# Tile 0's norms between the last retrieval layer and the second mixer moved into blocks 8 to 11, with its first two in-projection tiles inside the layer's loop and their weights loaded there, once

**Profile.** One profiled execution on the slowest core, in us unless ns is written; L12 is line 12 of the kernel. 1 busy time (PEld: TensorE's weight loads), 2 busy tenths in 40 slices (PEclk: granted clock), 3 DMA queues, 4 the chain that ended last, 5 costly groups with the idle time before them and its releaser, 6 DMA issues.

```text
span 2350.0 us, 25585 instructions
## 1 busy us (share of the span) xinstructions
PE 1799.8 (77%) x9657; PEld 768.5 (33%) x9657; DVE 1162.3 (49%) x2865; ACT 645.8 (27%) x1813; POOL 589.4 (25%) x516
## 2 busy tenths in 40 slices
PE   7999776656555567776555555569989999999998
PEld 3455442111111125442111111114445544444443
DVE  2335766676767556766676767554534311111111
ACT  2242333332333322333332333332432210000001
POOL 0001444444444431354444444430000000000000
PEclk9999998677778889997887778779999999999999
DMA  9596999999999987999999999996313399999996
GB/s 392 224 425 266 408 420 420 419 420 418 417 407 420 410 345 316 412 420 420 420 420 420 416 417 421 416 387 256 117 57 144 152 410 427 427 428 426 428 427 263
DMA packets 98217, 861.19 MB, mean 366 GB/s; under 512 B 11406, under 2 KB 11534, under 8 KB 12844
## 3 DMA queue, kind: packets, MB, share of 16 engines
q0 software_dynamic: 73728, 536.90, 55.3%
q1 hardware_dynamic: 24364, 322.62, 33.0%
HBM read 858.44 MB, written 1.05 MB: 366 GB/s over the span
## 4 chain that ended last, share of the span: by engine, by line
PE 45%; DMA 36%; DVE 8%; ACT 5%; issue 3%; POOL 3%; SPq 0%; POOLq 0%; DVEq 0%; ACTq 0%
DMA arena<-in_experts,arena 28%; PE bank L2021 12%; PE bank L2711 9%; PE bank L2359 8%; DMA ring<-in_experts,arena 5%; PE bank L2757 5%; DVE arena L1484 3%; PE bank L2721 2%; POOL arena L701 2%; PE bank L2125 2%; ACT arena L908 2%; PE bank L2137 1%; DMA arena<-in_w_up 1%; PE bank L2654 1%; ACT arena L903 1%
## 5 line engine op out<-in xcount | busy, mean ns | idle before, releaser
L2359 PE MATMUL bank<-arena 64*64 64x512 f32 x2080 | 342.5, 788 | 258.7 <-ACT arena L908 258.5
L2359 PE MATMUL bank<-ring,arena 64*64 64x512 f32 x2016 | 335.8, 796 | 227.9 <-ACT arena L908 227.6
L701 POOL DMA_INDIRECT arena<-in_experts,arena x260 | 300.3, 1155 | 655.9 <-PE bank L2359 347.2
L1484 DVE SCALAR_TENSOR_TENSOR arena<-arena,h 128x1024 f32<-128x1024 f32 x260 | 320.3, 1232 | 225.6 <-DMA arena<-in_experts,arena 224.0
L1484 DVE SCALAR_TENSOR_TENSOR ring<-ring,h 128x1024 f32<-128x1024 f32 x252 | 310.0, 1230 | 210.1 <-DMA ring<-in_experts,arena 209.4
L701 POOL DMA_INDIRECT ring<-in_experts,arena x252 | 288.9, 1146 | 318.3 <-PE bank L2359 275.7
L899 ACT ACTIVATE arena<-arena 128x2 f32<-128x2 f32 x256 | 52.1, 203 | 851.8 <-DVE arena L1484 466.5
L2359 PEld LDWEIGHTS bank<-arena 64*64 64x64 f32 x2080 | 80.9, 161 | 485.9 <-ACT arena L908 373.2
L2359 PEld LDWEIGHTS bank<-ring,arena 64*64 64x64 f32 x2016 | 79.6, 164 | 465.2 <-ACT arena L908 359.7
L2711 PE MATMUL bank<-ring,arena 128*64 128x512 f32 x768 | 223.5, 593 | 1.7 <-ACT arena L1101 1.2
L908 ACT ACTIVATE arena<-const,arena 128x128 f32<-128x128 f32 x512 | 177.6, 394 | 8.4
(11 more groups left out here) (430 smaller groups left out, 1829.6 us busy)
## 6 DMA issues: line engine op xcount, KB each, us to landing
ring<-in_w_gate SPq DMA_DIRECT2D x32, 2048.0 KB, 14.8
ring<-in_mod_w SPq DMA_DIRECT2D x20, 2048.0 KB, 11.5
arena<-in_w_up SPq DMA_DIRECT2D x16, 2048.0 KB, 20.9
arena<-in_w_down SPq DMA_DIRECT2D x16, 2048.0 KB, 15.9
ring<-in_w_up SPq DMA_DIRECT2D x16, 2048.0 KB, 16.3
ring<-in_w_down SPq DMA_DIRECT2D x16, 2048.0 KB, 11.5
ring<-in_w_in SPq DMA_DIRECT2D x9, 2048.0 KB, 7.3
ring<-in_peer_w_q SPq DMA_DIRECT2D x8, 2048.0 KB, 12.9
```

The source lines that it names most:

```text
L701: pool.indirect_dma_start(out=gslot(l, n), out_offset=None, in_=a["experts"], in_offset=bass.IndirectOffsetOnAxis(ap=idx_all[:, t, at:at + ...
L1484: ins = v.scalar_tensor_tensor(out=row, in0=row, scalar=1.0, in1=h[:, t], op0=ALU.mult, op1=ALU.mult, accum_out=act[:, t, HEAD * hh + k:HE ...
L2359: ins = pe.matmul(bank[2 * t + r][out_rows, :], diag[own_rows, PER * (j % 2) + k, own_rows], row[own_rows, 512 * c:512 * c + 512], start=j ...
```

**Timings so far.**

| | us |
|---|---|
| median of 3 runs | 2351.18 (2349.12 to 2351.82) |
| the profiled execution | 2351.76 |
| its span | 2350.0 |
| PE busy | 1799.8 (77%) |
| DVE busy | 1162.3 (49%) |
| ACT busy | 645.8 (27%) |
| POOL busy | 589.4 (25%) |

**Computes.**

```python
x = first_block(...)            # two layers; each ends in a retrieval layer:
    h2 = rms_norm(x, norm2_g[l]) * (1 + sc2) + sh2
    x = x + g2 * peer_ffn(h2, w_q[l], sub_keys[l], down[l], up[l])
...
return rms_norm(x, final_g)     # "nf1" in the kernel

def peer_ffn(h, ...):           # per token: 8 heads x 16 experts picked by top-k
    u = down[idx]; act = gelu(u . x); v = up[idx]
    return sum(gate * act * v)

def second_block(x, ...):
    z = rms_norm_2(x, g_mix) @ w_in      # "nmix", then 4904 output columns
    ...                                   # attention, linear attention, output projection, a mixture of experts
```

**Patch.** Four things change, all in layer 1 and what follows it.

- **Loads.** Stream "in2" becomes "in2_pre": the same two chunks, in the same two ring slots, but SP issues them ahead of its wait for the last gather. They now wait only for the query weights' last uses (`pq`), inside layer 1, and stay in their slots until the in-projection of tile 1 is done with them.
- **Norms of tile 0.** `add_experts(0)` of layer 1 moves to pick 10 of block 8, "nf1" to block 9 with its scale at pick 14, "nmix" to block 10 and its scale to pick 1 of block 11; the transposes to group (11,2), followed by PE's wait for ACT's copies. The row gains that the scales read move to PE group (8,3) and ACT groups (9,0) to (9,3), and from `gvec` to the place of tile 0's scores (`row_gains`), since `gvec` holds tile 1's scores until block 13. Two late modulation totals come two blocks earlier (`TOTALS`).
- **In-projection of tile 0.** The entries (1,0) and (0,0) are cut into four parts of two matmuls (`z_part`), one after each of the groups 108, 110, ... 122; ACT's copies follow two groups behind. They use PSUM banks 4 and 5, as before.
- **After the loop** PE starts with tile 1's transposes, then (1,1) and (0,1).

```diff
+Z_PRE = (1, 0)
+Z_KEPT = Z_PRE[-2:]
+Z_PARTS = 4 * len(Z_PRE)
+Z_PART_AT = {}
+for _n in range(Z_PARTS):
+    Z_PART_AT.setdefault(108 + (122 - 108) * _n // (Z_PARTS - 1), []).append((_n // 4, _n % 4))
...
-TOTALS = [{SHADOW + 1 + c: c for c in range(10)}, {SHADOW + 3: 10, SHADOW + 4: 11}]
+TOTALS = [{SHADOW + 1 + c: c for c in range(10)}, {SHADOW + 1: 10, SHADOW + 2: 11}]
...
+            load_weights("in2_pre", len(Z_PRE))
             wait_gathered(sp, 1, PICKS * NT - 1)
-            load_weights("in2", 2)
             load_weights("in2_third", 1)
...
+                    if l and g == 9 and i < 4:
+                        row_gain_out(i)
+                    if l and (g, i) == (9, 1):
+                        act_.wait_ge(S["x_peer"], NT + 1)
+                        tile_sum(x, h, 0)
+                    if l and (g, i) == (9, 5):
+                        tile_root("nf1", 0)
...
+                    if l and (g, i) == (11, 3):
                         tile_turned_out("tmix", 0)
+                    if l:
+                        for n, part in Z_PART_AT.get(j - 2, ()):
+                            if part == 3:
+                                z_out(Z_TILES[n])
...
-                        if l and (g, k) == (BLOCKS - 1, 5):
-                            tile_gained("nmix", 0, h, gvec[:, 0])
+                        if l and (g, k) == (8, 10):
+                            add_experts(0)
+                        if l and (g, k) == (9, 6):
+                            tile_mean("nf1", 0)
+                        if l and (g, k) == (9, 14):
+                            v.wait_ge(S["row_gain_ev"], 4)
+                            tile_gained("nf1", 0, x, row_gains[:, 1])
+                        if l and (g, k) == (10, 8):
+                            tile_mean("nmix", 0)
+                        if l and (g, k) == (11, 1):
+                            tile_gained("nmix", 0, h, row_gains[:, 0])
...
+            def z_part(n, part):
+                c, t = Z_TILES[n]
+                i = z_load(c, t)
+                if part == 0:
+                    wait_weight(pe, i)
...
+                for q in (2 * part, 2 * part + 1):
+                    ins = pe.matmul(bank[Z_BANK[n]][:, 0:ZC[c][1]], tile(hT[:, q], t), slot(i)[:, q], start=q == 0, stop=q == KT - 1,
+                                    skip_group_check=True)
+                if part == 3:
+                    ins.then_inc(S["pin2"], 1)
...
-                    if l and (g, i) == (BLOCKS - 1, 6):
+                    if l and (g, i) == (11, 2):
                         pe.wait_ge(S["normed"], normed("nmix", 1))
                         tile_transposes(h, 0)
+                        pe.wait_ge(S["turned_ev"], turned("tmix", 2))
+                    if l:
+                        for n, part in Z_PART_AT.get(j, ()):
+                            z_part(n, part)
...
-            z_tiles(0, 1)
             pe.wait_ge(S["normed"], normed("nmix", 2))
             tile_transposes(h, 1)
             pe.wait_ge(S["turned_ev"], turned("tmix", 4))
-            z_tiles(2, 3)
+            z_tiles((1, 1), (0, 1))
```

More of the change, by code:

```diff
@@ L86, with z_tile_to @@
 Z_ORDER = (1, 0, 2, 3, 4, 5, 6, 7, 8, 9)
-Z_TILES = [(1, 0), (0, 0), (1, 1), (0, 1)] + [(c, t) for c in Z_ORDER[2:] for t in range(NT)]
-Z_BANK = (4, 5, 6, 7, 4, 5, 6, 7) + 8 * (6,) + (4, 5, 2, 3)
+Z_PRE = (1, 0)
+Z_KEPT = Z_PRE[-2:]
+Z_TILES = [(c, 0) for c in Z_PRE] + [(c, 1) for c in Z_KEPT]
+Z_TILES += [(c, t) for c in Z_ORDER[2:] for t in range(NT) if t or c not in Z_PRE]
+Z_LATER = {0: (7, 7), 1: (6, 6), 2: (4, 5), 3: (6, 7), 4: (6, 6), 5: (6, 6), 6: (6, 6), 7: (6, 6), 8: (4, 5), 9: (2, 3)}
+Z_BANK = [4 + n % 2 if n < len(Z_PRE) else Z_LATER[c][t] for n, (c, t) in enumerate(Z_TILES)]
+Z_PARTS = 4 * len(Z_PRE)
+Z_PART_AT = {}
+for _n in range(Z_PARTS):
+    Z_PART_AT.setdefault(108 + (122 - 108) * _n // (Z_PARTS - 1), []).append((_n // 4, _n % 4))
 def z_tiles_to(c):
-    return Z_TILES.index((c, NT - 1)) + 1
+    return z_tile_to(c, NT - 1)
+def z_tile_to(c, t):
+    return Z_TILES.index((c, t)) + 1
 def rooted(tag, t):
@@ L449, in row_load, with z_load @@
             return wat["rows"] + r if r < 15 else wat["row_last"]
-        def z_load(c):
+        def z_load(c, t):
+            if c in Z_KEPT or (t == 0 and c in Z_PRE):
+                return wat["in2_pre"] + Z_PRE.index(c)
             i = Z_ORDER.index(c)
-            for tag, first in (("in2_last", 8), ("in2_fill", 3), ("in2_third", 2), ("in2", 0)):
+            for tag, first in (("in2_last", 8), ("in2_fill", 3), ("in2_third", 2)):
                 if i >= first:
@@ L833, in _, with z_out @@
             transposes_out("tcat")
+            def z_out(*tiles):
+                for c, t in tiles:
+                    n = Z_TILES.index((c, t))
+                    c0, width = ZC[c]
+                    act_.wait_ge(S["pin2"], n + 1)
+                    act_.activation(z[:, t, c0:c0 + width], bank[Z_BANK[n]][:, 0:width], ACT.Copy).then_inc(S["pin2_ev"], 1)
             def peer(l):
@@ L955, in _ @@
             peer(1)
+            for j in (GROUPS, GROUPS + 1):
+                for n, part in Z_PART_AT.get(j - 2, ()):
+                    if part == 3:
+                        z_out(Z_TILES[n])
             act_.wait_ge(S["x_peer"], 2 * NT)
@@ L1553, in peer @@
                     down(g)
-                    if g == 9:
+                    if l == 0 and g == 9:
                         add_experts(0)
@@ L2277, in pool_bands, with z_tiles @@
                         ins.then_inc(S["operands"], 1)
+            def z_part(n, part):
[3 more added lines that the diff above has]
+                    wait_weight(pe, i)
+                    earlier = [m for m in range(n) if Z_BANK[m] == Z_BANK[n]]
+                    if earlier:
+                        pe.wait_ge(S["pin2_ev"], earlier[-1] + 1)
+                for q in (2 * part, 2 * part + 1):
+                    ins = pe.matmul(bank[Z_BANK[n]][:, 0:ZC[c][1]], tile(hT[:, q], t), slot(i)[:, q], start=q == 0, stop=q == KT - 1,
+                                    skip_group_check=True)
+                if part == 3:
+                    ins.then_inc(S["pin2"], 1)
+            def z_tiles(*tiles):
+                for c, t in tiles:
+                    for part in range(4):
+                        z_part(Z_TILES.index((c, t)), part)
             def peer(l):
@@ L2404, in _ @@
             peer(1)
[L2406 to L2415, removed]
-                    accumulate(bank[Z_BANK[n]][:, 0:ZC[c][1]], [(tile(hT[:, q], t), slot(i)[:, q]) for q in range(KT)]).then_inc(
-                        S["pin2"], 1)
-            pe.wait_ge(S["turned_ev"], turned("tmix", 2))
-            pe.wait_ge(S["mod_ev"], 8 + 12)
-            z_tiles(0, 1)
             pe.wait_ge(S["normed"], normed("nmix", 2))
```

110 lines of the change are left out of this document (47 added, 63 removed).

**Estimate beforehand.** The prediction took layer 1 to be bound by DMA bytes. Loads +10.0, tail -4.0, clock +1.7 and moved work 0 gave +7.7 us on 2351.18, so 2358.9 us, with a range of 2353 to 2364.

**Effect.** New time over old: 1.0036, so close to no change.

The changed kernel takes 2359.0 us (median of 6 runs, 2357.3 to 2361.39), the kernel before beside it 2350.61 us (6 runs, 2349.12 to 2351.82). The ratio is 1.0036, with a 95% interval of 1.0023 to 1.0049: slower by 8.4 us, and the slowest run of the kernel before is faster than the fastest run of the changed one. The forecast was 2358.9. The profiled execution of the changed kernel took 2358.79 us with a span of 2357.0 us and a mean granted clock of 0.885; before it was 2351.76, 2350.0 and 0.891.

What follows compares the result with a forecast made beforehand.

Steps and rivals of the forecast that it cites:

- What bounds layer 1: Retrieval layer 1: limited by DMA bytes at a share of 1.01, about 420 GB/s; no engine is the limit.
- The loads, +10.0: Layer 1: two 2048 KB chunks push back gathers byte for byte, 5.05 us each; +10.0 us taken.
- Tile 0's work leaves the tail, -4.0: End of layer 1: tile 1's transposes start when "nmix" is scaled, 1591.3 instead of 1595.35; -4.0 us.
- The clock, +1.7: Behind PE's pause of about 10.6 us: work starts at 1.2 GHz, +1.7 us; bounds nothing and 3.5.
- Moved work, 0: Inside layer 1's loop: PE's parts and DVE's earlier sum fit in idle time; cost 0, sum's bounds -1 and +1.
- The shift passed on unchanged: From tile 1's transposes to the end: PE's order stays, so the shift reaches the end unchanged.
- The sign that the prediction gave: From tile 1's transposes to the end: distance as before, plus under 3 us.
- The sum: Whole kernel: +10.0 - 4.0 + 1.7 + 0 = +7.7 us, 2358.9 us against the median of 2351.18.
- Hidden loads: Layer 1: loads fill gaps between gathers and cost nothing; -2.3 us, 2348.9 us; chance 0.10.
- Starved gathers: Layer 1, blocks 8 to 15: moved work makes POOL issue gathers late; +5, about 2364 us; chance 0.12.
- The tail giving the whole 14 us: Tail: tile 1's chain shortens too, up to 14 us leave; -4.0, 2347 us, 2337 with hidden loads; chance 0.06.

Runs made afterwards that it cites:

- experiment 9: Changed kernel with one chunk loaded early, tile 0's sum in block 9, the other chunk's load waiting for the last gather but one: 2348.39 us, ratio 0.9986.
- experiment 3: Changed kernel without its two early loads, so two chunks of z are wrong; all moved work stays in the loop: 2347.17 us, ratio 0.9981.
- experiment 5: Changed kernel with twelve steps of unused matmuls on PE between the last group and tile 1's transposes: 2355.51 us, ratio 1.0022.
- experiment 2: Changed kernel with the loads back behind the last gather and tile 0's in-projection behind the loop; sum, norms and transposes stay moved: 2351.52 us, ratio 1.0001.
- experiment 4: Changed kernel with nine steps of unused matmuls on PE between the last group and tile 1's transposes: 2356.32 us, ratio 1.0018.
- experiment 8: Changed kernel with one chunk loaded early, the other behind the last gather, and tile 0's sum in block 9: 2349.2 us, ratio 0.9991.

**Why the prediction was right, point by point.**

- **What bounds layer 1: right.** Bytes do. The table above has three levels, 5 us apart; where the loads lie among the gathers, what was moved along with them, and where the sum stands changes a level by 0.7 us at most. From the last query load to the last pick the queues moved 250.14 + 2.10 MB before and 249.91 + 6.29 after, which is 416 GB/s in both. One reading of the earlier trace rows was a slice off: the slice from 1586 to 1645 us still stands at 6 (256 GB/s), and 1 to 3 follow only behind it; no term hangs on that.
- **The loads, +10.0: right.** 616.12 - 606.23 = 9.9 us, 4.95 a load, against 5.05 from the earlier trace rows. In absolute times the last pick moved by 9.3, since this execution's last query load was 0.6 us earlier. The prediction drew more from a rule than the rule says: the advice of the Trainium skill, "DMA: Bandwidth & Descriptors", "Rules for kernel authors", to issue a DMA early and wait for it late, speaks of the fixed setup cost alone, not of the bytes. At a share of 1.01 a load that was wholly overlapped with compute still cost 4.95 us, about its bytes' time (2.10 MB at 420 GB/s is 5.0); in experiment 9, issued into a share of 0.29, it cost the layer nothing. The same page of the Trainium skill says in "Issuing engines are not separate DMA queues" that DMAs run on the same 16 engines whichever engine starts them, and interleave; the 4.12 MB of gathers that gave way to 4.19 MB of weights agree.
- **Tile 0's work leaves the tail, -4.0: right.** From the last pick to the transposes 15.98 us instead of 21.09, that is 5.1 less; 1.05 of it is the last group, which took 2.59 us in this execution and 3.64 before, each at its own moment of the clock. The rest is 4.1.
- **The clock, +1.7: mis-sized, measured +3.8.** The transposes gave 0.93 us more and the 32 matmuls behind them 2.86, in sum above the upper bound of 3.5; experiment 3 gives 0.93 and 2.31. The step that failed is the row it was taken from: the earlier trace rows show one group of 2 us work behind a pause, so the loss was bounded by that group's length, and twice that as the upper end. Here two pieces of work lie behind the pause, the transposes and then 32 matmuls with a wait for ACT between them, and PEclk stood at 0.50 into both, until 1608 us. The trace of experiment 5 has 3.7 us of this loss gone.
- **Moved work, 0: right,** by experiments 2 and 3. The dip at the sum's new place was 1.9 us against the 1.0 expected. It shows hardly at the end, because the layer's dips come to nearly the same in both kernels: in stretches of 25 us the kernel before has 403 GB/s from 1345 to 1370 and 412 from 1470 to 1495, together (17 + 8) / 420 x 25 = 1.5 us, and the changed kernel has 421 and 420 there.
- **The shift passed on unchanged: nearly.** From the end of tile 1's first two in-projection tiles to the span's end it is 738.0 us, before 738.9. The sign that the prediction gave, under 3 us more from the transposes to the end, held with 2.8 only because of these 0.9.
- **The sum:** -0.6 (the earlier start) + 9.9 - 5.1 + 3.8 - 0.9 = +7.1 us against a span that is 7.0 longer. The forecast's +7.7 holds by its terms but for the clock; that the sum came out in spite of it is chance, since the clock's extra 2.1 us stand against 1.05 from the last group, 0.9 behind the tail and the earlier start. That forecast and median agree to 0.1 us is chance as well: the forecast was +7.7 on a median of 2351.18 of three runs, and it met +8.4 on 2350.61 of six.
- **The rivals.** Hidden loads: excluded by the table. Starved gathers: excluded by experiment 3. The tail giving the whole 14 us: excluded, the transposes start 5.1 us closer to the last pick, 4.1 without the last group, held by "nmix" as forecast.

What the forecast had not asked is whether the moved work is worth its loads at all. Experiment 1, which pays the same loads and moves nothing, is at 2358.28, the changed kernel at 2359.0, too close to be told apart. With tile 0's work in the tail the tail is 34.25 us, without it 35.49; 0.6 of the difference is the last group, at its own moment of the clock in each. The work that was taken out had filled a pause that PE must wait through anyway, and kept the clock up.

Open: why experiment 4's median is as low as experiment 5's, although its profiled execution has nearly the whole loss of the clock; why experiment 9 is only 0.8 us under experiment 8 in the median where its wait got shorter by 2.4 us; and why the medians of the changed kernel and of experiment 3, each against its own median of before, lie 12.6 us apart where the last picks lie 10.1. Single runs of one kernel scatter by some 3 us to either side, in experiment 4 by up to 6.6, which may be all of it.

**What to carry to other kernels.**

Before a load is moved forward, look at the DMA share of the stretch it goes to: where it was at 1.0 here, the load cost its bytes however early it was issued, and the gain must come from what waits for it later. Work that stands in a pause of TensorE costs only what it overruns the pause, so taking it out gives only that, and can cost the clock of what follows. The room for a load was where the stream of gathers ends: issued one gather before the last it was free, three before the last it cost its whole price. The place between was not tried.

**What the runs showed of the hardware.**

- The 16 DMA engines are nearly empty for about 4 us before the last gather of a stream is seen as landed (shares of 0.36 and 0.06 in experiment 8, 0.40 and 0.06 in the kernel before). A load of 2 MB put there was free; put two gathers earlier it cost 5.3 us (616.42 against 611.08).
- The granted clock was 0.95 in the 2 us in which TensorE came out of a pause of 2.72 us, and 0.50 in the next 2 us, while it did eight transposes (experiment 4); in experiment 5, where the pause was 0.15 us, it was 1.00 at the in-projection behind them.
- A stream of gathers and loads ran at a mean of 416 GB/s from the last query load to the last pick, in the kernel before and in the changed one, though their dips lie at different places (403 and 412 GB/s over 25 us before, 388 after).
- A 2 MB load among gathers that keep the DMA engines at a share of 1.01 took 4.9 to 5.0 us of the layer (611.1 against 606.2 us with one, 616.1 with two).
